# Sample attention of an 8-core decoder step: query stationary instead of cache stationary, and the conv taps on one engine

### Which function is being tuned?

```python
def token_mixer(h, pos, past_c, past_pe, conv_buf, p):
    ...
    q_lat = jnp.einsum('bshn,lhn->bshl', q_nope, p['w_uk'])
    ...
    o_lat = mla_attend(q_lat, q_pe, c_keys, pe_keys, pos)   # s = (q_lat.c + q_pe.k_pe) * scale; softmax; pr.c
    attn = jnp.einsum('bshl,lhv->bshv', o_lat, p['w_uv']).reshape(B, S, D_ATTN)
    u = glu_a * jax.nn.sigmoid(glu_b)
    cv, new_buf = causal_dwconv(u, conv_buf, p['w_dw'], p['b_dw'])   # 31 taps, 512 channels
    cv = jax.nn.silu(layer_norm(cv, p['g_cln'], p['b_cln']))
    out = jnp.concatenate([attn, cv], axis=-1) @ p['w_out']
    return out, c_new, pe_new, new_buf
```

### Which lines change?

The sample scores are made with the 64 query columns as the stationary operand and 512 cache columns moving, into the two halves of the output partitions (two halves of the cache), so scores stand with queries on the partitions. The softmax then runs along the free axis, the probabilities are transposed back (nine transposes), multiplied with the cache with 64 columns of them stationary, and the result is transposed and its two halves added with an identity and a shifted identity (`swap`). The scores move ahead of the wait for the normalised latents. The gather's layout follows. All four channel tiles of the taps go to VectorE, in another spread over its queue; ScalarE makes no products, GpSimd no sums. ScalarE takes the scaling of the far rows and the diagonal of tops from VectorE; the maximum over the eight key tiles is one strided reduction instead of three folds. Memory weights are split one step earlier, with a third pair of buffers.

```diff
@@ block.tensor
+            def past_scores():
+                wait_freed(pe, "q_lat")
+                pe.wait_ge(sem("lat_gathered"), 16 * PAGES)
+                pe.wait_ge(sem("q_rope_set"), 4)
+                for b in range(2):
+                    name = f"past_s{b}"
+                    fill(name, 6 + b)
+                    for l in range(KC):
+                        for half, rows in enumerate((LOWER, UPPER)):
+                            at = l * P + (2 * half + b) * 4 * PARTS
+                            nc.tensor.matmul(acc(name, 0, 512, rows).rearrange("p (a c) -> p a c", a=PAGES), q_lat[:, l, :],
+                                             lat_t[:, :, at:at + 4 * PARTS], start=l == 0, stop=False)
+                    for i in range(4):
+                        for half, rows in enumerate((LOWER, UPPER)):
+                            at = KC * P + (2 * half + b) * PARTS
+                            to = acc(name, 0, 512, rows).rearrange("p (a t c) -> p a t c", a=PAGES, t=4)[:, :, i, :]
+                            mm = nc.tensor.matmul(to, q_rope4[:, i, :], lat_t[:, :, at:at + PARTS], start=False, stop=i == 3)
+                    mm.then_inc(full(name), 1)
...
+            def turn_probs():
+                for b in range(2):
+                    wait_freed(pe, f"past_s{b}")
+                pe.wait_ge(sem("s_exped"), 1)
+                for b in range(2):
+                    name = f"probs{b}"
+                    fill(name, 6 + b)
+                    for t in range(4):
+                        mm = nc.tensor.transpose(acc(name, t * P, P), probs[:, (4 * b + t) * P:(4 * b + t + 1) * P], ident[:, :])
+                    mm.then_inc(full(name), 1)
+                fill("new_probs", 5)
+                nc.tensor.transpose(acc("new_probs", 0, R, slice(0, DEC_S)), probs[LOWER, PER_ROW // 2 * P:], ident[0:R, 0:R]
+                                    ).then_inc(full("new_probs"), 1)
...
+            def attend_past():
+                for name in ("probs0", "probs1", "new_probs", "new_rows"):
+                    wait_freed(pe, name)
+                pe.wait_ge(sem("gathered"), 16)
+                fill("o_past", 6)
+                for t in range(PER_ROW // 2):
+                    for half, rows in enumerate((LOWER, UPPER)):
+                        at = (t + half * PER_ROW // 2) * KV_LORA
+                        nc.tensor.matmul(acc("o_past", 0, KV_LORA, rows), probs_t[:, t, rows], past[:, at:at + KV_LORA],
+                                         start=t == 0, stop=half == 1 and t == PER_ROW // 2 - 1)
+                nc.tensor.matmul(acc("o_past", 0, KV_LORA, LOWER), new_probs_t[:, :], new_rows[:, :], start=False, stop=True
+                                 ).then_inc(full("o_past"), 1)
...
+            def turn_past_out():
+                wait_freed(pe, "o_past")
+                fill("o_lat", 6)
+                for l in range(KC):
+                    for i, both in enumerate((ident, swap)):
+                        mm = nc.tensor.matmul(acc("o_lat", l * R, R), o_rows[:, l * P:(l + 1) * P], both[:, 0:R], start=i == 0,
+                                              stop=i == 1)
+                mm.then_inc(full("o_lat"), 1)
...
-            for t in range(4):
-                values(t)
-            pe.wait_ge(sem("s_top1_found"), 1)
-            fill("s_top", TOP_BANK)
-            nc.tensor.transpose(acc("s_top", 0, P, slice(0, R)), s_top1[:, :], ident[:, :]).then_inc(full("s_top"), 1)
+            values(0)
+            values(1)
+            swap_tops()
+            values(2)
             scores(0)
-            expand_keys(1)
-            pe.wait_ge(sem("s_diag_made"), 1)
-            fill("s_tops", TOP_BANK)
-            nc.tensor.matmul(acc("s_tops", 0, R), ones[0:R, :], s_diag[:, :], start=True, stop=True).then_inc(full("s_tops"), 1)
-            for t in range(4, KEY_TILES):
-                values(t)
+            values(3)
+            turn_probs()
             turn_top(0)
+            values(4)
+            attend_past()
+            total_past()
+            values(5)
+            values(6)
+            turn_past_out()
+            values(7)
+            past_out()
             memory(0)
...
             expand_keys(0)
+            expand_keys(1)
             new_scores()
...
@@ block.scalar
                 nc.scalar.activation(x_sum[:, 0:FAR] if k == 0 else far_sq[:, k % 2, :], far[:, k, :], ACT.Square
                                      ).then_inc(sem("far_squared"), 1)
+                act.wait_ge(sem("far_squared"), k + 1)
+                nc.scalar.activation(far[:, k, :], far[:, k, :], ACT.Identity, scale=vec("g_pre_mix", k)
+                                     ).then_inc(sem("h_far"), 1)
...
-            def products(first, n=1):
...
+            def top_diagonal(hd):
+                wait_freed(act, f"top{hd}")
+                if hd > 0:
+                    wait_filled(act, f"tops{hd - 1}")
+                for i in range(2):
+                    nc.scalar.activation(top_diag[:, i, :], ident[0:HALF_Q, 0:HALF_Q], ACT.Identity, scale=top2[:, i:i + 1]
+                                         ).then_inc(sem("top_diag_made"), 1)
...
@@ block.vector
             def taps(first, n=1):
...
-                    for k in range(KU_DVE):
+                    for k in range(KU):
...
-            reciprocal(far_rstd[:, :], far_rstd[:, :], "far_total", "inverted")
             reciprocal(c_inv[:, :], c_inv[:, :], "c_total", "c_inverted")
+            reciprocal(far_rstd[:, :], far_rstd[:, :], "far_total", "inverted")
...
-                tops, at = halves[1], s[:, hd % SLOTS, :, :]
-                nc.vector.tensor_tensor(tops, at[:, 0:4, :], at[:, 4:8, :], ALU.max).then_inc(sem("tops_folded"), 1)
...
+                nc.vector.tensor_reduce(top1[:, :], s[:, hd % SLOTS, :, :].rearrange("p t q -> p q t"), AX_X, ALU.max
+                                        ).then_inc(sem("top1_found"), 1)
...
@@ block.gpsimd
-            def add_taps(first, n=1):
...
+            for n in range(3):
+                split_lo(pool, n)
...
```

More of the change, by code:

```diff
@@ L392, in rotary_far @@
                     at, width = CHUNKS[i]
-                    mm = nc.tensor.matmul(acc(f"key2_{i}", 0, width, rows), weights(PE_UNIT)[:, k, 64:128],
+                    mm = nc.tensor.matmul(acc("key2_far", 0, width, rows), weights(PE_UNIT)[:, k, 64:128],
                                           far[:, k, at:at + width], start=k == 0, stop=k == KD - 1)
-                    if k == KD - 1:
-                        mm.then_inc(full(f"key2_{i}"), 1)
+                if k == KD - 1:
+                    mm.then_inc(full("key2_far"), 1)
             def groups_total():
                 pe.wait_ge(sem("c_summed"), 1)
-                fill("c_total", 7)
+                fill("c_total", 6)
                 for weight, of in ((ones, c_sq[:, 0, :]), (eps_ones, x_sum)):
@@ L415, in spread_groups @@
                                      ).then_inc(full(name), 1)
-            for i in range(2):
-                fill(f"key2_{i}", key_banks[2][i])
+            def past_scores():
[16 more added lines that the diff above has]
+                    mm.then_inc(full(name), 1)
+            fill("key2_far", 4)
             for k in range(KD // 2):
@@ L429, in _ @@
             for k in range(KD // 2, KD):
-                mm = nc.tensor.matmul(acc("key2_2", 0, NEAR, UPPER), weights(PE_UNIT)[:, k, 64:128], h[:, k, :],
+                mm = nc.tensor.matmul(acc("key2_near", 0, NEAR, UPPER), weights(PE_UNIT)[:, k, 64:128], h[:, k, :],
                                       start=k == 0, stop=k == KD - 1)
-            mm.then_inc(full("key2_2"), 1)
-            last_of_unit[PE_UNIT] = "key2_2"
+            mm.then_inc(full("key2_near"), 1)
+            last_of_unit[PE_UNIT] = "key2_near"
+            past_scores()
             def memory(n, bank=MEM_BANK, between=None):
@@ L477, in expand_keys @@
                     mm.then_inc(full(name), 1)
[L479 to L496, removed]
             def new_scores():
-                pe.wait_ge(sem("ident_in"), 16)
+                pe.wait_ge(sem("ident_in"), 32)
                 fill("new_rows", 4)
@@ new lines, in new_scores, with swap_tops @@
+                nc.tensor.matmul(to, q_rope4[:, 2, :], new_rope[:, :], start=False, stop=True).then_inc(full("s_new"), 1)
+            def swap_tops():
+                pe.wait_ge(sem("s_own_top"), 1)
+                fill("s_top", 5)
+                nc.tensor.matmul(acc("s_top", 0, 1), swap[:, :], s_own[:, :], start=True, stop=True).then_inc(full("s_top"), 1)
+            def turn_probs():
[11 more added lines that the diff above has]
+                                    ).then_inc(full("new_probs"), 1)
@@ new lines, in total_past @@
+            def total_past():
+                pe.wait_ge(sem("s_den_made"), 1)
+                fill("s_den", 7)
+                for i, both in enumerate((ident, swap)):
```

(122 more changed lines are left out.)

300 lines of the change are left out of this document (113 added, 187 removed).

### What does the profiler show before the change?

The page is one execution under the profiler, slowest core; times in us unless marked ns, Lnnn a source line. Parts: engine busy times, 40 slices in busy tenths (PEclk is TensorE's granted clock), DMA queues, the critical chain, the costliest instruction groups (busy, mean ns, idle before and its releaser), DMA issues.

```text
span 452.7 us, 7572 instructions; the slowest of 8 cores (444.7 to 452.7 us)
## 1 busy us (share of the span) xinstructions
PE 417.7 (92%) x2999; PEld 370.9 (82%) x2999; DVE 233.5 (52%) x505; ACT 147.6 (33%) x321; POOL 124.5 (27%) x124
## 2 busy tenths in 40 slices
PE   6999989699898979898879999999999999999993
PEld 5998754289355966767769999999999999999993
DVE  2337997993173662747732633560657655540003
ACT  2317352223667622336255422415221111110120
POOL 0201598602055872656722010002010000000101
PEclk9799997965999897989989999999999999999998
DMA  7989953690001141111315997307688888885871
GB/s 192 329 237 322 330 199 82 204 321 10 1 0 48 48 71 48 46 48 47 95 48 190 298 358 273 94 1 249 218 262 275 286 288 274 280 287 204 265 257 51
DMA packets 26498, 80.74 MB, mean 178 GB/s; under 512 B 5792, under 2 KB 7936, under 8 KB 25952
## 3 DMA queue, kind: packets, MB, share of 16 engines
q1 hardware_dynamic: 25552, 75.81, 52.3%
q0 software_dynamic: 912, 4.46, 3.3%
HBM read 79.11 MB, written 1.14 MB: 177 GB/s over the span
## 4 chain that ended last, share of the span: by engine, by line
PE 75%; DVE 16%; issue 3%; POOL 2%; ACT 2%; DMA 1%; SPq 0%; DVEq 0%; POOLq 0%; ACTq 0%
PE ps L284 31%; PE ps L787 9%; PE ps L464 5%; PE ps L475 4%; PE ps L493 3%; PE ps L448 3%; PE ps L327 3%; PE ps L524 2%; DVE cv L1209 2%; PE ps L572 2%; PE ps L596 2%; PE ps L706 2%; POOL w_lo L261 2%; PE ps L736 2%; DMA near<-in_near_t 1%
## 5 line engine op out<-in xcount | busy, mean ns | idle before, releaser
L284 PE MATMUL ps<-h,ring 128*128 128x138 f32 (+2 forms) x976 | 120.5, 286 | 0.5 <-issue 0.4
L284 PEld LDWEIGHTS ps<-h,ring 128*128 128x128 f32 x976 | 119.5, 192 | 1.2 <-issue 0.6
L1583 POOL TENSOR_TENSOR cv<-cv,tap_part 128x336 f32<-128x336 f32 x30 | 33.1, 1105 | 72.5 <-ACT tap_part L847 71.3
L787 PE MATMUL ps<-hid,ring 128*128 128x136 f32 x352 | 41.0, 279 | 0.0
L787 PEld LDWEIGHTS ps<-hid,ring 128*128 128x128 f32 x352 | 40.9, 190 | 0.0
L1662 POOL TENSOR_TENSOR sq<-sq 128x138 f32<-128x138 f32 (+1 forms) x18 | 9.1, 507 | 102.8 <-ACT sq L1000 102.8
L1079 DVE RECIPROCAL inv_root<-root 128x138 f32<-128x138 f32 (+1 forms) x4 | 4.1, 1013 | 57.6 <-ACT root L798 57.6
L261 POOL TENSOR_TENSOR w_lo<-ring,w_hi 128x1024 fp32r<-128x1024 f32 x10 | 23.6, 2361 | 26.7 <-ACT w_hi L937 26.7
L1065 ACT ACTIVATE act_g<-fconv 128x128 f32<-128x128 f32 (+1 forms) x44 | 9.0, 251 | 62.3 <-DVE fconv L1537 62.3
L327 PE MATMUL ps<-far,ring 128*128 128x432 f32 x64 | 26.7, 576 | 2.2 <-DVE far L1105 2.2
L1209 DVE SCALAR_TENSOR_TENSOR cv<-u,vecs,cv 128x168 f32<-128x168 f32 x60 | 26.3, 503 | 0.0
(11 more groups left out here) (270 smaller groups left out, 807.9 us busy)
## 6 DMA issues: line engine op xcount, KB each, us to landing
ring<-in_units SPq DMA_DIRECT2D x122, 512.0 KB, 5.6
far<-in_far_t SPq DMA_DIRECT2D x8, 432.0 KB, 11.4
mem_v<-in_mem_t SPq DMA_DIRECT2D x1, 1024.0 KB
xk_s<-in_cache_k_t SPq DMA_DIRECT2D x1, 1024.0 KB, 9.6
xv_s<-in_cache_v_t SPq DMA_DIRECT2D x1, 1024.0 KB, 12.3
near<-in_near_t SPq DMA_DIRECT2D x4, 168.0 KB, 5.6
causal<-in_causal SPq DMA_DIRECT2D x1, 520.0 KB, 8.0
ring<-in_units SPq DMA_DIRECT2D x2, 256.0 KB, 4.3
```

The costliest lines, as they stand in the source:

```text
L284: mm = nc.tensor.matmul(acc(name, 0, width), w[:, k, :], src[:, k, at:at + width], start=k == order[0], stop=k == order[-1])
L787: mm = nc.tensor.matmul(acc(name, 0, OUT), weights(DOWN_AT + n)[:, b, :], hid[:, k, :], start=k == 0, stop=k == KF - 1)
L1583: nc.gpsimd.tensor_tensor(cv[:, SHARED, :], cv[:, SHARED, :], tap_part[:, w % 3, :, :], ALU.add).then_inc(sem("pool_tapped"), 1)
```

### What were the times without the change?

| | |
|---|---|
| median of 3 runs | 454.91 us (454.64 to 455.77) |
| profiled execution's own time / span of its slowest core | 454.58 / 452.7 us |
| spans of the 8 cores | 444.7 to 452.7 us |
| busy PE / DVE / ACT / POOL | 417.7 (92%) / 233.5 / 147.6 / 124.5 us |
| chain that ended last: PE / DVE | 75% / 16% |
| sample values times probabilities (L596) | 7.5 us on PE |
| products (L847 ACT) and sums (L1583 POOL) of the shared taps | 22.0 / 33.1 us |
| scaling of the far rows (L1105 DVE) | 5.8 us |
| busy DVE between 45 and 90 us, and between 105 and 150 us | 41.7 of 45 / 18.6 of 45 us |

### What was predicted before the run?

TensorE was taken to bound the mixer, nearly always busy from 90 to 240 us, unless VectorE makes it wait. Sum: 454.9 - 12 - 2.5 - 5 + 3 + 3 = 441.4 us; predicted 441.5, range 434 to 449 us.

### What happened to the run time?

The edit saved 5.2% of the run time.

| | before | after |
|---|---|---|
| median, us | 454.77 (454.23 to 455.77, 4 runs) | 431.58 (4 runs) |
| ratio of the two | | 0.948 (95% interval 0.945 to 0.951) |
| profiled execution / span of its slowest core | 454.58 / 452.7 | 430.28 / 428.5 |
| start of the products with the far rows' norm sum (`c_total`) | 81.4 | 77.5 |
| start of the spread of the latent norm (L414, now L417) | 90.4 | 83.1 |

The kernel is 23.2 us faster, 9.9 us more than forecast, and outside the range. In one execution of the kernel after (453.8 us, left out of the ratio) and in most of three experiments some cores ran slower at a granted clock about 0.05 lower, so for those experiments the median span of the other cores is given, called the median core, which is 451.3 us for the kernel before and 427.1 us for the kernel after.

The account below looks back on a forecast made before the run.

Parts of the forecast that it names:

- The scores become 12 us shorter: Sample scores on TensorE: eight half matmuls of 512 columns and sixteen of 128, about 6.5 us against 18.5; 12 us less.
- The sample's values become 2.5 us shorter: Sample's values in the mixer: transposes and 256-column halves cost some 6 us where 8.4 us stood; 2.5 us less.
- The waits for the low weights vanish, 5 us: GpSimd loses its tap sums, so the 3.6 us wait for low weights and a little elsewhere mostly vanish; 5 us less.
- the wait for that norm grows by some 3 us: Wait for the latent norm, 3.7 us, grows some 3 us as about eleven added VectorE taps fall ahead of it.
- VectorE's added taps: 62 further tap steps on VectorE at 0.44 to 0.50 us, 27 to 31 us; about eleven ahead of the latent norm.
- its saved work: VectorE ahead of the latent norm: ScalarE's far scaling pays 6 us, the earlier reciprocal 2.8 us.
- The scores no longer hide the scaling of the latents and the rotary keys: Scaling of latents and rotary keys in the mixer, no longer hidden by the scores, adds 3 us.
- The other side: VectorE becomes the bound: VectorE bounds up to the first head; first tops and low memory halves come 20 us late, time 458 us; slower 0.06.
- What the forecast let fit where VectorE was idle: The added taps beyond the about eleven ahead of the latent norm fit where VectorE was half idle; no time added.

### Why the prediction missed, and what the time came from

**The measured outcome and its main cause.** The kernel went from 454.8 to 431.6 us. The largest part, 11 to 12 of the 23.2 us, is the sample's scores, and there the stride of the stationary operand: the cache columns that were loaded into TensorE lay 36 elements apart, and a load took 332 ns instead of 192. With only the old score products put back into the new kernel it took 443.5 us, with the same old products on columns side by side 432.7 us, so the stride alone is 10.8 us there. Some 9 us of that are the products themselves, and 2 us the first keys behind them, which ran at half clock behind the strided products (9.0 us against 7.1). That the query is now the stationary side shortens the scores from 8.9 to 5.8 us, but only 1.1 us of it, less than the spread between runs, shows in the time.

The Trainium skill, "SBUF — State Buffer", section "Door 1: The DMA port swizzle", says that SBUF is read in lines of 16 bytes, and that accesses which go to a new line each time pay for it, so that four-byte elements may be strided by up to four for free. The trace agrees in direction: 36 elements of four bytes are nine such lines, and the load took 1.7 times as long.

**The scores become 12 us shorter.** Right in size: they took 18.5 us on TensorE and take 5.8 (84.4 to 90.3 us). The reason was not: the forecast took the 18.5 us for what the old form costs. A 64-column matmul took 421 ns in the mean there and 276 ns in the sample's values, the same shape, and it did not ask why. The other 1.5 us up to the first keys came mostly from the half unit of rotary keys just ahead, which ran at half clock before (2.4 us against 1.4).

**The sample's values become 2.5 us shorter.** Mostly missed: transposes, products and the last turning take 7.6 us where 8.4 stood, 0.8 us less, and the first products ran at half clock behind the wait of 3.7 us for the first top.

**The waits for the low weights vanish, 5 us.** Right in itself: they were 6.4 us and are gone. But the waits for VectorE's tops and variance grew, and the sum of TensorE's waits from 60 to 240 us went only from 23.0 to 19.0 us. All that follows the start of the keys won 2.8 us, with the values' share in it, where 7.5 had been forecast for the two.

**The step that failed: "the wait for that norm grows by some 3 us".** The wait shrank from 3.7 to 0.4 us, and TensorE reached the spread of the norm 7.3 us earlier (5.4 us in the median of the cores). This term, +3 forecast and -7.3 measured, is 10.3 us, as much as the whole miss; the others nearly cancel by the same milestones (scores and what stands ahead of them 2.2 us more than forecast, the scaling 3 us that did not come, all behind the first keys 4.7 us less). Not all of an earlier spread reaches the end, as the single edits below show. The forecast set VectorE's added taps against its saved work and found it later; it did not follow what TensorE waited for. Before, the seventh far tile stood in VectorE's queue behind four taps that took 6.25 us, while GpSimd added taps of its own and folded the memory squares. Timelines of VectorE, GpSimd and TensorE in the kernel before (start us, us):

```profile
61.08 6.25 DVE L1209 SCALAR_TENSOR_TENSOR cv<-u,vecs,cv 128x168 f32<-128x168 f32 x4
67.25 1.15 DVE L1105 TENSOR_SCALAR far<-far,vecs 128x864 f32<-128x864 f32 x1
...
61.52 1.89 POOL L1583 TENSOR_TENSOR cv<-cv,tap_part 128x336 f32<-128x336 f32 x2
63.36 4.58 POOL L1566 TENSOR_TENSOR mem_k<-mem_k 128x1024 f32<-128x1024 f32 x3
...
68.46 5.94 PE L327 MATMUL ps<-far,ring 128*128 128x432 f32 x8 [2.25 <-DVE far L1105]
```

TensorE waited 2.2 us and then ran eight instructions in 5.94 us at half clock instead of 3.15. After, the taps beside the fold are nearly as slow (four in 4.94 us), but the far tiles come from ScalarE, and no far matmul waits. Moving only that scaling made the old kernel 5 to 7 us faster (450.0 us), and moving only it back made the new one 2.5 us slower. The other part is the order of two reciprocals, 2.7 us of VectorE taken out of TensorE's wait; undone alone it cost 1 to 2 us at the end (432.8 us).

The Trainium skill, "SBUF — State Buffer", section "Who interferes with whom", says that a VectorE instruction with two inputs in SBUF and a GpSimd instruction that reads SBUF contend for a shared pair of ports under an exclusive lock, and that the second stands still until the first has finished. A tap has two such inputs, and the trace agrees: a tap takes 386 ns in the median, and the longest, 2,474 ns, stood beside that fold. No run took the fold away, so that it is what holds the taps is not shown by an experiment.

**"The scores no longer hide the scaling of the latents and the rotary keys", 3 us.** Did not come: the keys start as the scores end, at 90.3 us, and no wait stands before them. Behind them the second pair of keys is now made ahead of the values, which start at 98.0 us without a wait, where TensorE waited 2.0 us for ScalarE before; no run changed that order alone.

**The other side: VectorE becomes the bound.** It came in part. With 60 of the 124 taps left out the new kernel's median core span was 10 us less (417.1 against 427.1). What the forecast let fit where VectorE was idle is the second bound of the mixer, and it also hides early gains and losses: with the far scaling back on VectorE the norm's spread came 4.4 us later and the end 2.5. No run shares the taps among three engines in the new kernel, so whether giving them all to VectorE gained or lost is not shown.

**What is not settled.** The parts do not add up. With far scaling, stride and reciprocal order changed in the old kernel, 9.5 us were won (median core span 441.1 against 450.6), not 17 or more. Two things stood in the way. On three of four cores of one die the scores ran at half clock behind a wait of 1.4 to 2.8 us, and a load then takes 333 ns even without a stride. And on the core that kept the clock TensorE waited 6.6 us for ScalarE behind the scores, so that its keys' start, 5.7 us earlier than on a core at half clock, was worth 0.6 us in its span (436.1 against 436.7). With the query stationary, a wait of 3.1 us at the same place cost the clock only until 92 us. That the new form lets the clock return, while a stream of loads and 64-column products holds it down, is what these runs show side by side; no run changed only the form behind one and the same wait. How the last 14 us between 441.1 and 427.1 split between the clock, the form, the order of keys and values and the taps on one engine is open.

### What carries over to other kernels?

When one matmul shape costs more in one place than in another, read the rows of the weight loads before changing the form: a stationary operand with its columns side by side may give nearly all of the gain. If a stretch takes the same time at both clocks, as these strided products did, look for something that the clock does not touch. And before counting an engine's added work as a delay, follow the one tile the bounding engine waits for: taking that tile's producer out of a slow stretch of a queue won 2.2 us of waiting here and 2.8 us of half clock behind it. A gain at an early milestone still has to pass the next engine's queue before it counts.

### What did the runs show of the hardware?

- A load of 128 stationary float32 columns took 332 ns with a step of 36 elements, at clock 0.98 and 0.50 alike, and with columns side by side 192 ns at full and 333 ns at half clock.
- In a stream of strided loads, with TensorE shown as busy throughout and no standstill over 0.42 us in the 7 us ahead of it, the clock fell to half (0.98 in one stretch of 4 us, 0.50 in the next). From 94 to 98 us it was 0.50 on all eight cores, and 1.00 on all eight with columns side by side.
- Cores of one execution part ways: behind waits for the same norm one core kept clock 1.00 (2.65 us of waiting) and three dropped to 0.50 (1.4 to 2.8 us).
- The maximum over eight key tiles, now one strided reduction, took 2,098 ns, 130 ns more than the three folds of before together (1,068 + 532 + 368 ns).
